# The first block of products taken by halves of the rows for both token blocks, in a two-block transformer kernel

**Profile.** One profiled execution on the slowest core, in us unless ns is written; L12 is line 12 of the kernel. 1 busy time (PEld: TensorE's weight loads), 2 busy tenths in 40 slices (PEclk: granted clock), 3 DMA queues, 4 the chain that ended last, 5 costly groups with the idle time before them and its releaser, 6 DMA issues.

```text
span 941.4 us, 12794 instructions
## 1 busy us (share of the span) xinstructions
PE 911.5 (97%) x4391; PEld 739.1 (79%) x4391; DVE 692.7 (74%) x966; ACT 535.7 (57%) x862; POOL 239.1 (25%) x223
## 2 busy tenths in 40 slices
PE   6999999999999999999989999999999999999996
PEld 5888777788787888888868899687788788778775
DVE  5858678757667578777776444799989887886884
ACT  6656765775357444344455446453765585675663
POOL 4696056399712011111016301014200000000000
PEclk9999999999999999999999999999999999999998
DMA  8656855645664989999536657433463195996971
GB/s 268 192 167 195 279 161 175 214 140 184 209 216 146 330 292 308 319 299 325 189 112 201 200 146 262 153 131 117 134 216 125 51 308 185 324 332 237 317 257 46
DMA packets 117399, 199.20 MB, mean 212 GB/s; under 512 B 6449, under 2 KB 65009, under 8 KB 117089
## 3 DMA queue, kind: packets, MB, share of 16 engines
q1 hardware_dynamic: 111440, 176.78, 57.7%
q0 software_dynamic: 5904, 21.72, 7.1%
HBM read 197.41 MB, written 2.62 MB: 212 GB/s over the span
## 4 chain that ended last, share of the span: by engine, by line
PE 82%; DVE 11%; ACT 3%; DMA 2%; issue 2%; SPq 0%; POOL 0%; DVEq 0%; ACTq 0%
PE lin L2733 19%; PE lin L2735 19%; PE lin L2734 19%; PE turn L2924 3%; PE sco L2733 2%; PE sco L2735 2%; PE sco L2734 2%; PE lin L2821 2%; PE lin L2822 2%; DVE w_lo L1762 2%; PE lin L2812 2%; DMA raw<-in_w_exp_up_dram 1%; PE turn L2977 1%; DVE raw_r L1757 1%; PE sco L3043 1%
## 5 line engine op out<-in xcount | busy, mean ns | idle before, releaser
L1762 DVE TENSOR_TENSOR w_lo<-raw,w_hi 128x1024 fp32r<-128x1024 f32 x220 | 286.5, 1314 | 107.2 <-ACT w_hi L1067 105.1
L1067 ACT ACTIVATE w_hi<-raw 128x1024 fp32r<-128x1024 f32 x220 | 229.3, 1059 | 111.2 <-PE lin L2735 88.1
L2733 PE MATMUL lin<-w_hi,a_hi 128*128 128x512 f32 (+2 forms) x592 | 234.8, 397 | 0.4 <-DVE w_lo L1762 0.4
L2735 PE MATMUL lin<-w_hi,a_lo 128*128 128x512 f32 (+2 forms) x592 | 228.0, 385 | 0.0
L2734 PE MATMUL lin<-w_lo,a_hi 128*128 128x512 f32 (+2 forms) x584 | 224.6, 385 | 0.0
L2733 PEld LDWEIGHTS lin<-w_hi,a_hi 128*128 128x128 f32 x592 | 111.6, 189 | 26.7 <-issue 4.4
L2735 PEld LDWEIGHTS lin<-w_hi,a_lo 128*128 128x128 f32 x592 | 111.5, 188 | 23.0
L2734 PEld LDWEIGHTS lin<-w_lo,a_hi 128*128 128x128 f32 x584 | 110.3, 189 | 20.0
L925 POOL TENSOR_SCALAR stat<-stat 128x2 f32<-128x2 f32 (+1 forms) x26 | 8.1, 312 | 193.7 <-ACT idk_t L1211 133.8
L1037 POOL TENSOR_SCALAR stat<-stat 128x1 f32<-128x1 f32 x2 | 1.1, 566 | 207.8 <-ACT idk_t L1734 207.8
L972 POOL TENSOR_SCALAR rows<-rows,c_col 128x1024 f32<-128x1024 f32 x16 | 49.8, 3112 | 2.2 <-POOL mod L973 1.5
(11 more groups left out here) (534 smaller groups left out, 1889.1 us busy)
## 6 DMA issues: line engine op xcount, KB each, us to landing
raw<-in_w_in_dram SPq DMA_DIRECT2D x76, 512.0 KB, 4.2
arena<-in_w_ada_dram POOLq DMA_DIRECT2D x32, 512.0 KB, 5.4
mod<-in_w_exp_down_dram SPq DMA_DIRECT2D x28, 512.0 KB, 6.1
raw<-in_w_ffn_gate_dram SPq DMA_DIRECT2D x22, 512.0 KB, 5.4
raw<-in_w_ffn_up_dram SPq DMA_DIRECT2D x22, 512.0 KB, 5.9
raw<-in_w_ffn_down_dram SPq DMA_DIRECT2D x22, 512.0 KB, 4.3
rows<-in_w_ada_dram SPq DMA_DIRECT2D x16, 512.0 KB, 4.3
raw<-in_w_o_dram SPq DMA_DIRECT2D x16, 512.0 KB, 4.6
```

Source lines behind the costliest of these rows:

```text
L1067: act.activation(w_hi[:, s, :], raw[:, s, :], ACT.Copy).then_inc(hi_ready, 1)
L1762: dve.tensor_tensor(w_lo[:, s, :], raw[:, s, :], w_hi[:, s, :].bitcast(F32), ALU.subtract)\
L2733: pe.matmul(dst, l_hi, r_hi, start=start, stop=False)
L2735: return pe.matmul(dst, l_lo, r_hi, start=False, stop=stop)
```

**Old kernel.**

- median of three executions: 943.01 us
- the profiled execution: 943.1 us, its span 941.4 us
- TensorE (PE) busy: 911.5 us, 97% of the span
- VectorE (DVE) busy: 692.7 us, 74%
- ScalarE (ACT) busy: 535.7 us, 57%
- GpSimd (POOL) busy: 239.1 us, 25%
- moved by DMA: 199.20 MB, 212 GB/s on average

**Task.**

```python
def first_block(x, ...):                      # x: (1, 256, 1024)
    h = rms_norm(x, ln_mix_pre[l])            # x * rsqrt(mean(x*x) + 1e-6) * ln_mix_pre
    z = h @ w_in[l]                           # (256, 1024) @ (1024, 5824)
    qa, ka, va, cq, ckv, k_rope, g_a, g_b = jnp.split(z, offs, axis=-1)
    ...                                       # two attentions, gates, FFN
# second_block: retention, sparse attention, mixture of 16 experts
```

**Modification.** The units of `in0` are taken in two halves: units 0 and 1 for token block 0, then for token block 1, then units 2 and 3 for token block 0, then for token block 1. The transposes `x1.2` stand directly ahead of the first products of token block 1, and `x1.3` directly ahead of those of units 2 and 3 for token block 0. ACT and DVE take up the new order: units 0 and 1 ahead of half 1 of token block 0; then half `x1.2`, unit 2, half `x1.3`, unit 3; and ACT makes the squares after unit 3, and not between unit 3 and `x1.2`. The number of instructions is the same.

```diff
@@ ACT
             gained_hi(0)
-            split_to(1)
+            split_to(2)
             gained_hi(1)
+            gained_hi(2)
+            split_to(3)
+            gained_hi(3)
             split_to(4)
             for t in range(NT):
                 act.wait_ge(x_in[t], 16)
             squares("x1", [x[:, t, :] for t in range(NT)])
-            gained_hi(2)
-            gained_hi(3)
@@ DVE
             gained_lo(0)
-            split_to(1)
+            split_to(2)
             gained_lo(1)
+            gained_lo(2)
+            split_to(3)
+            gained_lo(3)
             split_to(4)
-            gained_lo(2)
-            gained_lo(3)
@@ TensorE, turned_block
                 if label == "x1":
-                    for part in range(3):
-                        high(part, 0)
-                        rest(part, 0)
-                    turn_second(label, *rows_from)
-                    high(3, 0)
+                    for half in range(2):
+                        for t in range(NT):
+                            if (half, t) in ((0, 1), (1, 0)):
+                                pe.wait_ge(x_in[1], 16)
+                                turn_all(f"x1.{2 + half}", [col(x[:, 1, :], 4 * half + k) for k in range(4)])
+                            for part in (2 * half, 2 * half + 1):
+                                high(part, t)
+                                rest(part, t)
+                    unit_at[0] += 4
+                    return
```

**Predicted.** TensorE was taken as the bound: four stalls of 3.95 us in in0 and DVE's queue put in1 at 28.64 against 24.60 us, +4.0, taken as +4.1. Profiled 943.1 + 4.1 = 947.2, median 947.1 us; range 944.9 to 950.0.

**Effect.** Change in run time: +0.44%.

The changed kernel took 946.78 us (median of 8 runs, 945.47 to 950.41) against 943.02 us before. The ratio is 1.0044, with a 95% interval of 1.0033 to 1.0056: slower by 3.8 us. The prediction was 947.1 us, in a range of 944.9 to 950.0. Of all executions timed for this document one, of the version with both transposes early, took 5178.81 us; it is not counted in that version's ratio, and why it took so long is not known.

What follows compares the result with a forecast made beforehand.

Steps and rivals of the forecast that it cites:

- What bounds the kernel: TensorE, busy 911.5 of 941.4 us: a moved start of in1 moves what follows; at most 0.9 us to gain.
- Part 1: Units 0 and 1 for token block 0, up to 14.94 us: nothing moves, cost 0.
- Parts 2 and 3: From transposes x1.2 through in0's end: stalls of 1.5, 0.6, 1.1 and 0.75 us; TensorE ends in0 at 28.05, not 24.09.
- the four waits: TensorE before high(0,1), rest(0,1), high(3,0), rest(3,0), for ACT's and DVE's rows, then their unit 3: 3.95 us in sum.
- Part 4: Queues behind on DVE and ACT: DVE's unit 4 low part releases in1 at 28.64 us; ACT's later squares cost 0.
- Rival A: Stalls in in0 covered, only 0.9 us of slack could change: 942.2 to 943.0 us; no difference 0.07, gain 0.02.
- Rival B: TensorE's clock falls through the stalls between 15 and 28 us: +1.6 to +3.2, 948.7 to 950.3 us; chance 0.12.
- Rival C: A later TensorE wait absorbs 1 to 3 of the 4 us: 944.2 to 946.2 us; chance 0.12.

Runs made afterwards that it cites:

- the version with both transposes early: Changed kernel with x1.2 turned ahead of high(1,0), x1.3 ahead of high(1,1), and unit 3 taken ahead of half x1.3 on ACT and DVE: 943.88 us, ratio 1.0009.
- the gaps filled: Changed kernel plus stand-in matmuls of 512 columns, results unused, in TensorE's four gaps (5, 2, 4 and 3 of them): 946.96 us, ratio 1.0043.
- the stand-ins at the start: Changed kernel, all four waits left in, plus stand-in matmuls on the identity while TensorE waits at its start: 944.06 us, ratio 1.0017.
- unit 3 in front: Changed kernel, but ACT and DVE take unit 3 ahead of the half x1.3, not behind it: 946.98 us, ratio 1.0043.

**Why the prediction was right, point by point.**

**What bounds the kernel** held. What the stage lost came out at the end: with the gaps filled the stage is 4.0 us longer and the span 3.9 (945.3 and 941.4). The medians say 3.8 us in the first measurement and 5.2 in the second, against the 4.1 that were forecast. That the first came within 0.3 us of 947.1 is in part luck: the sum had the clock up throughout, both traces of the changed kernel show it fallen, and how many executions share that fall moves the median.

**Part 1** (nothing moves up to the transposes) held but for the clock: first product to transposes 5.49 us (15.48 - 9.99) against 5.30.

**Parts 2 and 3**, by distances of starts, forecast and then measured in the changed kernel's first trace:

| stretch | forecast | measured |
|---|---|---|
| transposes x1.2 to `high(0,1)` | 16.86 - 14.94 = 1.92 | 17.31 - 15.48 = 1.83 |
| `high(0,1)` to `rest(0,1)` | 17.91 - 16.86 = 1.05 | 18.47 - 17.31 = 1.16 |
| `rest(0,1)` to transposes x1.3 | 20.25 - 17.91 = 2.34 | 22.45 - 18.47 = 3.98 |
| transposes x1.3 to `high(3,0)` | 23.16 - 20.25 = 2.91 | 25.23 - 22.45 = 2.78 |
| `high(3,0)` to `rest(3,0)` | 24.37 - 23.16 = 1.21 | 26.58 - 25.23 = 1.35 |
| `rest(3,0)` to `in1` | 28.64 - 24.37 = 4.27 | 30.84 - 26.58 = 4.26 |

Every handoff is right to 0.15 us, and the four waits add up to 4.0 us by the starts, against 3.95. The one term that is off by 1.6 us is that of ten matmuls between the waits, and its cause is the clock. With the gaps filled the stage took 18.96 us against a forecast of 28.64 - 9.64 = 19.00.

**Part 4** held: DVE's row of work, not ACT's squares and not TensorE, released `in1`, with a wait of 0.33 us in brackets. ACT had unit 4 done at 28.3 us, 1.3 ahead of DVE's 29.56 (1.0 was forecast), so the squares cost nothing. And from the angles' cast to unit 4's low part it took 29.56 - 26.44 = 3.12 us, as before.

**Rival A** (the stalls are covered) did not occur. Its condition, some 2.9 us of products between a transposing and its first `rest`, was borne out by the two runs that moved `x1.2`: with 2.9 us (15.15 + 0.46 - 12.68) there was no wait, and with 2.1 (15.07 + 0.46 - 13.46, the clock having risen in between) one of 0.7 us by the starts, 0.44 in brackets. In the five traces with `x1.2` early that have such a wait, product time and wait add up to 2.6 to 2.8 us, so the condition was put a little high.

**Rival B** (the clock) was undervalued. It got a chance of 0.12; the clock fell in both traces of the changed kernel, and in a third with the same two waits (the stand-ins at the start), but not in the fourth (unit 3 in front). Its price, put at 1.6 to 3.2 us, was 1.6. The median was spared in part, since by the times it does not fall in most runs. The row that this chance rested on, full clock behind a wait of 1.12 us, has one wait behind some 30 us of dense work; the change has two that end 1.2 us apart.

The prediction also read the trace of before wrongly: it says that the clock was low only at the start. It was low once more behind the longest wait of all, that of the earlier trace rows, with 512 columns 0.43 us apart where they are 0.23 apart elsewhere:

```profile
167.98 1.56 PE L3043 MATMUL sco<-arena 64*128 64x128 f32 x8 [2.12 <-ACT probs L1229]
...
170.06 0.63 PE L2734 MATMUL lin<-w_lo,a_hi 128*128 128x512 f32 x1
170.49 0.63 PE L2735 MATMUL lin<-w_hi,a_lo 128*128 128x512 f32 x1
```

All 14 traces have this wait of 2.1 to 2.2 us, and in 7 of them (the kernel before, the changed kernel twice, and four others) the clock fell behind it, in the other 7 it did not. So the kernel before already had a row in which a short wait brings the clock down, and a chance above 0.12 would have followed from it. (There the fall costs less than its slow matmuls: in the 7 traces without it TensorE waits 1.0 us for DVE a little later, and in the 7 with it this wait is gone.)

The Trainium skill (TensorE: Matmul & The Clock Gate, Part 1) ties the half rate to idling, and by it single waits of this size would have left the clock up. The measurements decide against that: the clock fell behind a single wait of 2.12 us in the trace of before, and behind 1.23 and 0.43 us in the changed kernel. The Trainium skill (the same page, A second HAM failure mode: psum-queue depth-cycling) says that frequent short idles between groups of matmuls make the clock swing. The traces here agree with that in so far as the falls come behind short waits, in some runs and not in others.

**Rival C** (part of it absorbed) is not seen: with the gaps filled 3.9 of 4.0 us arrive, and the medians of the changed kernel (3.8 and 5.2 us) are within the spread of that.

**What to carry to other kernels.**

A transpose that another engine must first round and split needs products between itself and its first reader. Here 2.8 us of them cover the whole turn-around. One unit and `high(0,1)` together are that long at the slow clock (2.9 us, no wait); at the fast one they are 1.9 to 2.1 us and leave a wait of 0.4 in brackets. With none between them, TensorE stood still for 1.5 and then 0.7 us. When a step is moved on one engine, look at what stands behind it in the queues of the others: ACT took unit 3 at 24.11 us, which it had taken at 13.65 before, because it was queued behind rows that were not yet turned. This cost TensorE two waits, 0.95 and 0.9 us by the starts, and taking unit 3 first won 1.1 us of the stage back. And a new order may only pay once what covered it is gone: by halves was worth nothing with a slow clock at the start and 0.7 us with a fast one.

**What the runs showed of the hardware.**

TensorE's clock fell to 1.2 GHz behind two waits of 1.23 and 0.43 us (1.5 and 0.7 us by the starts) with 0.5 us of work between them, in three of four traces that have them, and not in the one with the gaps filled by stand-ins. Eight matmuls of 512 columns then started 0.41 to 0.43 us apart, and one or two more were slow in part, a cost of 1.6 us. Behind a single wait of 2.1 to 2.2 us, further on at about 170 us, the clock fell in 7 of 14 traces.

Stand-ins on the identity matrix while TensorE waits for its first data brought the first product to 2.4 GHz in each of the six traces that had them (0.70 us for two matmuls against 1.19). The first product itself came no earlier or later for it: at 9.13 to 9.82 us, against 8.87 to 9.99 without them. In one of the six the clock fell again some 1.8 us later, behind waits of 1.17 and 0.56 us, while waits of 1.62 and 0.55 us at the same place in another left it up. So waits of this size decide nothing alone: whether the clock falls differs from run to run, and what decides it stays open.

The granted clock in the busy times by stage reads 0.83 where the clock had fallen, but 1.00 in the slow stretch at the start, so the distance of the starts is the safer row for that. Nor does a mean over the whole run settle it: 0.998 or more goes with a slow start too.
